# Routing ahead of a mixture of experts: the last block of rows turned unscaled, the norm applied to the logits, and sums and slot table of the first three blocks made beforehand

**Trace summary.** The page is one execution under the profiler, slowest core; times in us unless marked ns, Lnnn a source line. Parts: engine busy times, 40 slices in busy tenths (PEclk is TensorE's granted clock), DMA queues, the critical chain, the costliest instruction groups (busy, mean ns, idle before and its releaser), DMA issues.

```text
span 668.3 us, 7103 instructions
## 1 busy us (share of the span) xinstructions
PE 561.4 (84%) x2497; PEld 336.8 (50%) x2497; DVE 287.0 (43%) x674; ACT 165.1 (25%) x327; POOL 104.8 (16%) x152
## 2 busy tenths in 40 slices
PE   3499999879999999899798669999998887888720
PEld 2378778667787754354464364445443333333200
DVE  4568644873536354566764552223222222211105
ACT  5244466633535222222311000101100000000000
POOL 2610032332112000100101110221221111110000
PEclk9599999889999999999989757999998898889875
DMA  8803340330302461000006982999999999999518
GB/s 315 284 3 127 95 157 0 127 126 1 126 1 84 168 243 72 2 31 1 32 1 270 414 340 103 419 420 418 419 419 420 420 417 422 419 419 419 238 61 338
DMA packets 33894, 146.87 MB, mean 220 GB/s; under 512 B 6235, under 2 KB 6398, under 8 KB 21566
## 3 DMA queue, kind: packets, MB, share of 16 engines
q1 hardware_dynamic: 28542, 135.60, 51.0%
q0 software_dynamic: 4736, 8.66, 3.6%
q10 hardware_dynamic: 576, 2.10, 0.8%
HBM read 142.15 MB, written 12.58 MB: 232 GB/s over the span
## 4 chain that ended last, share of the span: by engine, by line
PE 29%; SPq 16%; DMA 7%; DVE 5%; issue 4%; ACT 1%; POOL 0%; POOLq 0%; DVEq 0%; ACTq 0%
SPq L499 11%; PE pa L969 10%; PE pa L1119 8%; SPq L502 5%; DMA ring<-in_w_expert_up 4%; PE po L1144 3%; PE pt L919 2%; DMA ring<-y_scratch 2%; PE ps L1039 2%; PE ps L1014 2%; PE pt L1108 1%; PE ps L1098 1%; PE po L1025 1%; DMA work<-xn_scratch,idx 1%; DVE upper L1324 1%
## 5 line engine op out<-in xcount | busy, mean ns | idle before, releaser
L1119 PE MATMUL pa<-upper,work 128*64 128x512 f32 x176 | 86.9, 651 | 18.0 <-DMA act_t<-in_w_expert_up 8.4
L1119 PE MATMUL pa<-ring,work 128*64 128x512 f32 x256 | 85.6, 635 | 4.2 <-DMA ring<-in_w_expert_up 4.2
L969 PE MATMUL pa<-ring,upper 128*128 128x512 f32 x192 | 87.8, 601 | 0.0
L1515 DVE SCALAR_TENSOR_TENSOR memq<-memq,gw,pa 128x256 f32<-128x256 f32 x16 | 7.7, 480 | 130.2 <-ACT memq L883 130.2
L969 PE MATMUL pa<-ring_r 128*128 128x512 f32 x160 | 63.4, 396 | 0.0
L1119 PEld LDWEIGHTS pa<-upper,work 128*64 128x64 f32 x176 | 25.8, 151 | 74.6 <-issue 72.8
L969 PE MATMUL pa<-x_sb_r,ring_r 128*128 128x512 f32 x128 | 53.9, 421 | 4.1 <-DVE ring_r L1415 4.1
L969 PEld LDWEIGHTS pa<-ring,upper 128*128 128x128 f32 x192 | 35.1, 192 | 39.4 <-issue 39.4
L969 PE MATMUL pa<-x_sb_r,act_t_r 128*128 128x512 f32 x128 | 51.0, 398 | 0.0
L969 PE MATMUL pa<-ring_r,memq_r 128*128 128x512 f32 x128 | 42.6, 410 | 8.4 <-DVE act_t_r L1409 8.4
L654 POOL TENSOR_TENSOR carrier<-half_neg 1x1 f32<-1x1 f32 x32 | 10.9, 342 | 213.8 <-ACT gates_w L897 193.0
(11 more groups left out here) (207 smaller groups left out, 941.8 us busy)
## 6 DMA issues: line engine op xcount, KB each, us to landing
ring<-in_w_expert_down SPq DMA_DIRECT2D x16, 1024.0 KB, 26.1
ring<-in_w_expert_gate SPq DMA_DIRECT2D x16, 1024.0 KB, 23.2
ring<-in_w_expert_up SPq DMA_DIRECT2D x16, 1024.0 KB, 26.2
ring<-in_w_in SPq DMA_DIRECT2D x6, 2048.0 KB, 8.7
upper<-in_w_expert_gate SPq DMA_DIRECT2D x11, 1024.0 KB, 23.9
upper<-in_w_expert_up SPq DMA_DIRECT2D x11, 1024.0 KB, 26.2
upper<-in_w_expert_down SPq DMA_DIRECT2D x11, 1024.0 KB, 26.1
ring<-in_w_out SPq DMA_DIRECT2D x3, 2048.0 KB, 8.7
```

The source lines that it names most:

```text
L969: last = pe.matmul(dst[:, :], x, y, start=(i == 0), stop=(i == len(pairs) - 1))
L1119: last = pe.matmul(pa[u][half, :].rearrange("p (w f) -> p w f", w=2), x_t[:, u, k, half], expert_gu(2 * p + s)[:, :, k, :], start=(k == 0) ...
L1515: dve.scalar_tensor_tensor(h_sb, silu, gw[:, p % LISTS, :], pa[p % 2][:, FE:2 * FE], ALU.mult, ALU.mult).then_inc(h_ready, 1)
```

**Timings so far.**

- time of the profiled execution: 670.03 us
- its span in the trace: 668.3 us
- TensorE busy: 561.4 us (84%), mean granted clock 0.92
- VectorE / ScalarE / GpSimd busy: 287.0 (43%) / 165.1 (25%) / 104.8 us (16%)
- last output projection of block 3 ended, by its addition on VectorE: 374.41 us
- scaling of block 3 (VectorE), beside a memset on GpSimd: 376.86, 2.26 us
- its eight transposes / its logits (TensorE): 379.18, 1.97 us / 381.93, 3.63 us
- its routing on VectorE to the selection: 385.86 to 389.41 us
- sums and counts over four blocks (TensorE): 389.47 to 393.09 us
- first slot table (TensorE): 392.94, 1.87 us
- SyncE's wait for the stores of the rows, after the last logits' wait: 13.4 us
- granted clock of TensorE, 355 to 374 / 380 to 404 us: 1.00 / 0.50

**Computes.**

```python
def rms_norm(x, g):
    xf = x * lax.rsqrt(jnp.mean(x * x, axis=-1, keepdims=True) + EPS)
    return xf * g

def hier_moe(xn, w_rg, b_rg, w_re, b_re, w_g, w_u, w_d):
    pg = softmax(xt @ w_rg + b_rg)                      # 4 groups
    g_idx, g_gate = argmax(pg), max(pg)
    le_sel = (xt @ w_re + b_re).reshape(-1, 4, 8)[:, g_idx]
    top_w, top_i = lax.top_k(softmax(le_sel), 2)        # 2 of 8 experts
    ...
    h = silu(xt @ wg[e]) * (xt @ wu[e])
    out = out + (h * combine[:, e]) @ wd[e]

x = x + concatenate([y_lru, y_diff, y_mem]) @ w_out
x = x + hier_moe(rms_norm(x, norm2_g), ...)
```

**Modification.** For all blocks the rows are turned unscaled, straight from `x_sb`, and the inverse root is applied to the logits together with the bias; the scaling for the store to DRAM moves behind the features, beside the logits. The group logits get eight columns, so that `route` needs no copy of them. The clearing of `xg` moves from GpSimd to ScalarE. The running sums of blocks 0 to 2, their places and their part of the first pair's token column are made ahead of block 3's turn; for block 3 one product with the triangle is added to the accumulated sums. The first gather waits for a table of tokens alone (`first_index`), which is made ahead of block 3's weights. The table's copy `tab_e` is gone.

```diff
-NR = NG + NE
+NGP = 8
+NR = NGP + NE
...
+        iota_1 = sb("iota_1", [P, CAP])
...
-        tab_e = table(2, TB, 6)
...
         h_bank, tab_bank = ps[count_bank], ps[1 - count_bank]
+        cum_bank, first_bank, last_cum = po[0], po[1], tab_bank
...
+                link(pool.tensor_scalar(iota_1[:, :], iota_s[:, :], 1.0, None, ALU.add))
...
 
-            pool.wait_ge(pv_done, nm + len(diff_units))
-            pool.wait_ge(ss_ready, len(sums))
-            pool.wait_ge(pt_done, PT[('yd', TB - 1)] + 1)
-            pool.memset(xg, 0.0).then_inc(xg_clear, 1)
...
             def gather(r, p):
                 n, g = r * PAIRS + p, p % 2
-                pool.wait_ge(idx_ready, n + 1)
+                if isinstance(n, int) and n == 0:
+                    pool.wait_ge(first_index, 1)
+                else:
+                    pool.wait_ge(idx_ready, n + 1)
...
                     act_e.wait_ge(r_exp_in, b + 1)
                     act_e.activation(rt[:, 1, b, 0:8], rt[:, 1, b, 0:8], ACT.Exp).then_inc(r_exp_out, 1)
-                if k[0] == 'x2':
+                if k == ('x2', TB - 1):
+                    act_e.wait_ge(ss_ready, len(sums))
+                    act_e.wait_ge(more_consts, 1)
+                    act_e.activation(xg[:, :, :].rearrange("p u d -> p (u d)"), ones[:, 0:1].to_broadcast([P, 2 * D]), ACT.Copy,
+                                     scale=0.0).then_inc(xg_clear, 1)
+                if k[0] == 'lo':
                     act_e.wait_ge(scaled2, k[1] + 1)
                     act_e.dma_start(n_v[k[1]], xs2[k[1] % 2]).then_inc(xn_stored[k[1]], 16)
 
...
 
             def x2_turn(b):
-                v = xs2[b % 2].rearrange("q (p k) -> q k p", k=KT)
-                pe.wait_ge(scaled2, b + 1)
+                v = x_sb[:, b, :].rearrange("q (p k) -> q k p", k=KT)
+                pe.wait_ge(wo_added, WO[('wo1', (b, 1))] + 1)
                 for h in range(2):
                     transposes(('x2', b, h), [(v[:, 4 * h + i, :], i * P) for i in range(4)])
 
...
                     last = pe.matmul(dst[:, 0:NR], x2_t[b % 2][:, i, :], wr[:, i, :], start=(i == 0), stop=(i == KT - 1))
                 last.then_inc(ps_done, 1)
+
+            def early_sums():
+
+                pe.wait_ge(more_consts, 1)
+                pe.wait_ge(sel_ready, TB - 1)
+                pe.wait_ge(sc_ready, NT[('yd', TB - 1)] + 1)
+                v = sel[:, :, :].rearrange("p b e -> p (b e)")
+                n = TB - 1
+                pe.matmul(cum_bank[:, 0:n * NE], tri[:, :], v[:, 0:n * NE], start=True, stop=False)
+                for c in range(1, n):
+                    last = pe.matmul(cum_bank[:, c * NE:n * NE], ones[:, :], v[:, 0:(n - c) * NE], start=False, stop=(c == n - 1))
+                last.then_inc(early_cum, 1)
+                bank(ps, PS, ps_freed, ('cum', 0))
+                for c in range(n):
+                    pe.matmul(last_cum[:, 0:NE], ones[:, :], sel[:, c, :], start=(c == 0), stop=False)
+
+            def early_table():
+
+                pe.wait_ge(first_hot, 1)
+                for b in range(TB - 1):
+                    pe.matmul(first_bank[:, 0:1], onehot[:, 0, b, :], tok[:, b:b + 1], start=(b == 0), stop=False)
...
                 if k[0] == 'dv':
                     diff_values(k[1])
+                if k == ('x2', TB - 1):
+                    early_sums()
...
                         pe.wait_ge(wr_ready, 1)
+                    if k[1] == TB - 1:
+                        early_table()
                     logits(k[1])
 
...
 
-            pe.wait_ge(sel_ready, TB)
-            dst = bank(ps, PS, ps_freed, ('cum', 0))
-            v = sel[:, :, :].rearrange("p b e -> p (b e)")
-            pe.matmul(dst[:, 0:TB * NE], tri[:, :], v, start=True, stop=False)
-            for c in range(1, TB):
-                last = pe.matmul(dst[:, c * NE:TB * NE], ones[:, :], v[:, 0:(TB - c) * NE], start=False, stop=(c == TB - 1))
-            last.then_inc(ps_done, 1)
-            dst = bank(ps, PS, ps_freed, ('cnt', 0))
-            for c in tb:
-                last = pe.matmul(dst[:, 0:NE], ones[:, :], sel[:, c, :], start=(c == 0), stop=(c == TB - 1))
-            last.then_inc(ps_done, 1)
+            def late_places():
+
+                pe.wait_ge(sel_ready, TB)
+                pe.matmul(last_cum[:, 0:NE], tri[:, :], sel[:, TB - 1, :], start=False, stop=True).then_inc(ps_done, 1)
+                pe.wait_ge(first_hot, 2)
+                pe.matmul(first_bank[:, 0:1], onehot[:, 0, TB - 1, :], tok[:, TB - 1:TB], start=False, stop=True).then_inc(first_tab, 1)
+
+            def counts():
+
+                dst = bank(ps, PS, ps_freed, ('cnt', 0))
+                for c in tb:
+                    last = pe.matmul(dst[:, 0:NE], ones[:, :], sel[:, c, :], start=(c == 0), stop=(c == TB - 1))
+                last.then_inc(ps_done, 1)
+
+            late_places()
+            counts()
 
             def slot_table(r, p):
 
                 n, u = r * PAIRS + p, p % 2
-                pe.wait_ge(oh_ready, n + 1)
-                if not (isinstance(n, int) and n == 0):
+                if isinstance(n, int) and n < 2:
+                    pe.wait_ge(weighed, TB)
+                else:
+                    pe.wait_ge(oh_ready, n - 1)
+                if isinstance(n, int) and n == 0:
+                    pe.wait_ge(logits_ready, TB)
+                else:
                     pe.wait_ge(idx_ready, n)
                 for b in tb:
-                    last = pe.matmul(tab_bank[:, 0:6], onehot[:, u, b, :], tab_e[:, u, b, :], start=(b == 0), stop=(b == TB - 1))
+                    last = pe.matmul(tab_bank[:, 0:6], onehot[:, u, b, :], tab_r[:, b, 2 * p:2 * p + 2, :].rearrange("p e c -> p (e c)"), start=(b == 0), stop=(b == TB - 1))
                 last.then_inc(tab_done, 1)
 
             def x_turn(r, p):
...
                 link(dve.tensor_scalar(cols[:, C_DH:C_DH + 1], cols[:, C_DH:C_DH + 1], 1.0 - LAM_INIT, None, ALU.mult))
+                dve.memset(br[:, NG:NGP], NEG)
+                dve.memset(wr[:, :, NG:NGP], 0.0)
                 link(dve.tensor_copy(wr[:, :, 0:NG], wr_g[:, :, :]))
-                dve.tensor_copy(wr[:, :, NG:NR], wr_e[:, :, :]).then_inc(wr_ready, 1)
+                dve.tensor_copy(wr[:, :, NGP:NR], wr_e[:, :, :]).then_inc(wr_ready, 1)
...
                     dve.wait_ge(pa_done, PA[('v', TB - 1)] + 1)
                 if b >= 2:
-                    dve.wait_ge(pt_done, PT[('x2', b - 2, 1)] + 1)
                     dve.wait_ge(xn_stored[b - 2], 16)
                 dve.tensor_scalar(xs2[b % 2], x_sb[:, b, :], st_in[:, 1, n:n + 1], None, ALU.mult).then_inc(scaled2, 1)
...
                 lg, iota8 = lg_sb[:, b, :], iota_s[:, 0:8]
-                grp, gexp, gmax, w, gsel = rt[:, 0, b, :], rt[:, 1, b, :], rt[:, 2, b, :], rt[:, 3, b, :], rt[:, 4, b, :]
+                grp, gexp, gmax, w, gsel = lg[:, 0:NGP], rt[:, 1, b, :], rt[:, 2, b, :], rt[:, 3, b, :], rt[:, 4, b, :]
                 le, emax, one, two, tmp = (rt[:, c, b, :] for c in (6, 7, 8, 9, 11))
                 dve.wait_ge(logits_ready, b + 1)
-                link(dve.memset(grp, NEG))
-                link(dve.tensor_copy(grp[:, 0:NG], lg[:, 0:NG]))
                 link(dve.max(out=gmax, in_=grp))
                 link(dve.max_index(out=rti[:, 0, b, :], in_max=gmax, in_values=grp))
...
-                link(dve.tensor_tensor(pr, lg[:, NG:NR].rearrange("p (g e) -> p e g", g=NG),
+                link(dve.tensor_tensor(pr, lg[:, NGP:NR].rearrange("p (g e) -> p e g", g=NG),
...
-                link(dve.tensor_scalar(tab_r[:, b, :, 1], tab_r[:, b, :, 1], tok[:, b:b + 1], None, ALU.add))
+                dve.tensor_scalar(tab_r[:, b, :, 1], tab_r[:, b, :, 1], tok[:, b:b + 1], None, ALU.add).then_inc(weighed, 1)
+
+            def places(blocks, p):
+
+                n = len(blocks)
+                c = slice(blocks[0], blocks[0] + n)
+                return dve.tensor_tensor(onehot[:, p % 2, c, :].rearrange("p b (e s) -> p b e s", e=2),
+                                         iota_1[:, :].unsqueeze(1).unsqueeze(1).to_broadcast([P, n, 2, CAP]),
+                                         posm[:, c, 2 * p:2 * p + 2].unsqueeze(3).to_broadcast([P, n, 2, CAP]), ALU.is_equal)
+
+            def positions(blocks, cum):
+
+                n = len(blocks)
+                c = slice(blocks[0], blocks[0] + n)
+                dve.scalar_tensor_tensor(posm[:, c, :], cum[:, 0:n * NE].rearrange("p (b e) -> p b e", b=n),
+                                         1.0, sel[:, c, :], ALU.add, ALU.mult).then_inc(cum_read, 1)
+
+            def early_places():
+
+                dve.wait_ge(early_cum, 1)
+                positions(tb[:-1], cum_bank)
+                dve.wait_ge(cum_read, 1)
+                places(tb[:-1], 0).then_inc(first_hot, 1)
+
+            def late_places():
+
+                dve.wait_ge(ps_done, PS[('cum', 0)] + 1)
+                positions(tb[-1:], last_cum)
+                dve.wait_ge(cum_read, 2)
```

(47 more changed lines are left out.)

**Predicted.** The prediction took the weight stream, restarted by the first gate/up product, as the bound: the first gather issued 6 to 7 us earlier, less 4 us or so of contention, about 2.7 us off 670.7, gives 668.0 us, range 664.8 to 669.8.

**Outcome.** New time over old: 0.9835, so faster.

The changed kernel takes 659.39 us (median, 658.52 to 661.76) against 670.62 (670.34 to 671.08): the ratio is 0.9835, with a 95% interval of 0.9818 to 0.9852, so 11.2 us less. The profiled execution took 659.43 us with a span of 657.6.

A forecast was written before the change was run, and what follows sets the result against it.

The forecast's parts named there:

- the sum: Last block: first gather issued 6 to 7 us earlier, less 4 us or so of contention, about 2.7 us off 670.7.
- the first gate/up product sets the weights' stream, one for one: After the last routing: whatever makes the first gate/up product end earlier comes off the end one for one.
- the last block gives much less than its routing saves: Block 3's routing: index some 9 us earlier, but the gather waits for the rows' store; about 2.7 us won.
- The price of contention: First gather, beside 3 MB of weights just issued: 8.9 us, up to 10.5, against 4.2 before; costs 4 us or so.
- the way to the other side: First gather lands at 401, TensorE runs more of the first gate/up product at low clock: 672.5 us; slower 0.07.

**Why the prediction was wrong.**

The prediction said 668.0 us, 2.7 us less, in a range of 664.8 to 669.8. The kernel took 659.4, which is 11.2 us less, and 660.0 in a second comparison, which is 9.7 less. The gain comes mainly from two places: 4.1 to 6.0 us from the stretch of the output projections, where blocks 0 to 2 are worked, and 3.4 to 3.7 us from the last block. The first had no term in the sum.

**The step that failed: the sum had no term for blocks 0 to 2, and they lay on the path.** It counted only what happens behind block 3's last projection. But the change turns the rows unscaled in all four blocks. In two traces of either kernel the stretch from the first to the last addition of the output projections took 129.0 and 129.2 us before, and 124.9 and 123.2 after: 4.1 and 6.0 us less, the largest piece of the difference.

Of this, 2.2 us are waits that the change removed. Before, VectorE waited for GpSimd's inverse root and scaled a block's rows ahead of the attention weights of the running unit, and TensorE stood 2.18 us for those; with the rows turned unscaled it stood 1.08. This happened at block 0 and at block 1, 1.1 us each. With blocks 0 to 2 put back in the old manner, and the last block left as changed, both waits were back, the last block kept its length (34.9 us, 35.3 with the change), and the kernel took 663.6 us, 3.5 to 4.2 more than the changed kernel. The shorter routing and the rest of the change add about 0.5 us to the 2.2.

The remaining part is the clock's. Both traces of before had a stretch of low clock at 281 to 287 us, worth 1.5 us, right after that idle time, and neither trace of the change had it. That the change took it away is not shown: the kernel with blocks 0 to 2 put back had the same idle time of 2.18 us and kept the high clock. In the second trace of the changed kernel a stretch of low clock around 330 was shorter as well, by 1.7 us; it differs between two traces of the same program, so this is chance.

**That the first gate/up product sets the weights' stream, one for one, holds in the traces.** The queues moved 33 GB/s just ahead of the refill, which is the first load into the slot that this product frees, and 420 GB/s behind it. From the refill to the last load issued it was 189.65 us before and 189.60 after. From the refill to the end of the span it was 253.2 to 256.4 us in the eight traces of all kernels. This spread of 3 us is as large as what was won at the refill in two variants. With the sixth expert's loads held until the first gather had landed, the last block was 3.1 us shorter and the time 659.3, unchanged. With the fifth expert's loads held as well it was about 3 us shorter and the time 658.9, 1.1 less than the changed kernel beside it.

**That the last block gives much less than its routing saves holds, and its size was nearly right.** Forecast were 2.7 us, measured 3.4 (38.6 to 35.3 us, from the last addition to the refill; 38.8 and 35.05 in the second traces, 3.7 us). The index was there at 379.5, but the gather waited for the store of the rows until 381.5 and was issued at 382.6. In the kernel before it was issued 22.1 us after the last addition, now 13.5: 8.6 us sooner, where 6 to 7 were forecast. Most of the missed 2 us was the store's: it was issued 1.5 us sooner after that addition instead of 1, as the memset of GpSimd no longer ran beside the scaling (2.26 us before, 0.75 after), and its way took 9.2 us instead of 10.2. The longer first product took 1.0 us of it back.

**The price of contention was right.** The gather took 8.41 us against 4.19, where 8.9 was forecast. With the sixth expert's three loads held until it had landed, it took 4.1 us. The Trainium skill, DMA: Bandwidth & Descriptors, section Queues, rings and completion order, says that each DMA engine takes turns between the queues that have work for it, a packet at a time. The traces agree: beside weights a store or a gather of rows took 7.3 to 11.5 us, and almost alone a store took 2.6 and a gather 3.6.

**That TensorE would do more of the first product at the low clock was named as the way to the other side, and it came, small.** From the features of the first gather to the refill it took 10.3 us before and 11.3 after.

**What is left hangs on the clock in part, and is not settled.** The two traces of the changed kernel differ by 1.66 us around 330. In the first of them alone the last pair's product escaped the low clock, and the way from the refill to the read-back of the results was 234.1 us instead of 235.9 (235.5 and 236.0 before). The Trainium skill, TensorE: Matmul & The Clock Gate, section What's actually happening, says that the hardware's look at activity is free-running and doesn't restart with a kernel, so that the same kernel can meet it differently; the traces of this case agree, by the 1.66 us that lie between two traces of one program. By span, the two pairs of traces differ by 10.7 us (668.3 and 657.6) and by 11.1 (669.8 and 658.7):

| us won | first pair | second pair |
|---|---|---|
| start to the first addition of a projection | 1.2 | 0.15 |
| first to last addition | 4.1 | 6.0 |
| last addition to the first refill | 3.4 | 3.7 |
| refill to the read-back | 1.4 | 0.1 |
| read-back to the end | 0.6 | 1.1 |

So the waits and the shorter work of the program carry about 2.6 us in the projections and 3.4 to 3.7 in the last block, some 6 us together. Why the medians differ by 10 to 11 was not shown for the rest. One more variant has the same gap: with only the unscaled turn of all four blocks, and sums, tables and memset as before, the time was 665.5 us, 5.5 to 6.1 more than with the whole change, while its trace was longer by 0.6 us in the projections and by 1.0 in the last block.

**What to carry to other kernels.**

When a change touches a helper that runs once per block, price every block, not only the one that the change is named after: look up on the timeline, at each call, what stands behind it on the same in-order engine and who waits for that. A small operation that waits for a third engine (here the scaling, for an inverse root) holds up all that is queued behind it, even where its own result is wanted much later; here that was 1.1 us of TensorE's time at each of two blocks. And once a stage is cut, name the next link before pricing the gain: here the index became 2 us too early for the store, with the store out of the way the slot tables came next, and 3 us won there gave about 1 us or none in the time.

**What the runs showed of the hardware beyond that.**

- VectorE's scaling of 128x1024 took 0.75 us alone and 2.26 and 2.27 us beside GpSimd's memset of 128x2048 (1.80 us), in two different kernels.
- After a standstill of TensorE of 2.18 us the clock fell in two traces and held in a third, with nearly the same work on both sides of it.
- Two traces of one kernel agree to 0.01 us over 80 us of attention work, once their starts are put over each other. Behind it a stretch of low clock was longer in one of them, and all their difference in the projections, 1.66 us, came there.
